# A decoder step on eight cores: the gated projection starts with four weight pieces on half of the input's columns

### What is the reference?

```python
p = x @ w_in                                   # columns [q | k | v | a | g], each 1024 wide
u = a * sigmoid(g)                             # the gated part (GLU)
A = dilated_attention(q, k, v)                 # 8 heads x 128, three dilations combined
c = silu(layer_norm(causal_depthwise_conv(u, w_dw, width=31) + b_dw))
z = concat([A, c]) @ w_out
h = layer_norm(alpha * x + z)                  # LayerNorm 1
y = layer_norm(alpha * h + relu(h @ w_up)**2 @ w_down)
```

### Which lines change?

The first four weight pieces (a and g of chunks 0 and 1) and the left 536 columns of the input are loaded in five groups of input tiles, each group's weights side by side for the four pieces; then the right 528 columns come in four groups, and pieces 4 and 5 follow. TensorE computes chunks 0 and 1 together, first on the left columns (two tiles of 264 and 272), then on the right (264 and 264), each time in all eight banks, input tile by input tile. Sigmoid and gate product follow that order, with a fourth `sig` buffer. Three taps follow the last gate product of chunk 1; the nine taps that stood between chunk 1's tiles are no longer there. In the output projection, the subtract and multiply steps of LayerNorm 1 are put one behind a product rather than two; its `hT` steps stay at two.

```diff
+XA = 536
+XT4 = [(0, 264), (264, 272), (536, 264), (800, 264)]
+FIRST = [(0, 4), (4, 8), (8, 12), (12, 14), (14, 16)]
...
         else:
-            drain(2)
+            drain(2 if todo and todo[0][0] == "hT" else 1)
...
-        half(0)
+        for g, (c0, c1) in enumerate(FIRST):
+            src = winF_d[:, c0 * 512:c1 * 512].rearrange("p (k n) -> p k n", k=4)
+            pool.h.dma_start(out=slots[:, 0:4, c0:c1, :].rearrange("p k c n -> p k (c n)"), in_=src) \
+                .then_inc(*M.up16("first%d" % g, "w"))
+            pool.h.dma_start(out=xo[:, c0:c1, 0:XA], in_=xoA_d[:, c0:c1, :]).then_inc(*M.up16("first%d" % g, "x"))
         for i in range(4):
-            xo_load(i)
-        half(1)
-        for i in range(4, 8):
-            xo_load(i)
-        for k in range(2, 6):
+            pool.h.dma_start(out=xo[:, 4 * i:4 * i + 4, XA:NX], in_=xoB_d[:, 4 * i:4 * i + 4, :]) \
+                .then_inc(*M.up16("second%d" % i, 0))
+        for k in range(4, 6):
             w_load(k)
...
-        for c in range(16):
-            for j in range(2):
-                pe.wait_ge("half%d%d" % (j, c // 8), 0)
-                pe.wait_ge("xo%d" % (c // 2), 0)
-                for ti, (t0, n) in enumerate(XT3):
-                    mm = pe.h.matmul(ps(3 * j + ti, n), slots[:, j, c, :], xo[:, c, t0:t0 + n],
-                                     start=(c == 0), stop=(c == 15))
...
+        for hf in range(2):
+            for c in range(16):
+                if hf == 0:
+                    pe.wait_ge("first%d" % [c0 <= c < c1 for c0, c1 in FIRST].index(True), "x")
+                else:
+                    pe.wait_ge("second%d" % (c // 4), 0)
+                for ch in range(2):
+                    for x in "ga":
+                        for ti in (2 * hf, 2 * hf + 1):
+                            t0, n = XT4[ti]
+                            b = FB[("gl", ch, ti, x)]
+                            if c == 0:
+                                take(b)
+                            mm = pe.h.matmul(ps(b, n), slots[:, 2 * ch + (x == "g"), c, :], xo[:, c, t0:t0 + n],
+                                             start=(c == 0), stop=(c == 15))
...
-        for ch in range(1, 8):
+        for ch in range(2, 8):
...
-                if ch:
-                    conv_taps(4 if ti == 1 and ch > 1 else 3, ch - 1 if ch < 3 or ch % 2 == 0 else ch - 2)
...
+            if (ch, ti) == (1, 3):
+                conv_taps(3, 1)
+            elif ch >= 2:
+                conv_taps(4 if ti == 1 else 3, ch - 1 if ch < 3 or ch % 2 == 0 else ch - 2)
```

More of the change, by code:

```diff
@@ L330, in front_banks @@
 def front_banks():
-    order = [("gl", ch, ti, x) for ch in range(1, 8) for ti in range(3) for x in "ag"]
+    order = [("gl", ch, ti, x) for ch in range(2, 8) for ti in range(3) for x in "ag"]
     order += [("k", h, t) for h in range(8) for t in range(5)]
@@ L339, in front_banks, with gl_tiles, gl_last @@
                 order += [("st", q, x) for q in range(3) for x in range(2)]
-    bank = {g: (6 + i) % 8 for i, g in enumerate(order)}
-    bank.update({("gl", 0, ti, x): ti + (3 if x == "g" else 0) for ti in range(3) for x in "ag"})
-    return bank
+    bank = {g: (2 + i) % 8 for i, g in enumerate(order)}
+    bank.update({("gl", ch, ti, x): 4 * ch + 2 * (x == "g") + ti % 2 for ch in range(2) for ti in range(4) for x in "ag"})
+    return bank
+def gl_tiles(ch):
+    return XT4 if ch < 2 else XT3
+def gl_last(ch):
+    return len(gl_tiles(ch)) - 1
 def slot_event(k):
     if k < 16:
-        return ("gl", k // 2, 2, "ag"[k % 2])
+        return ("gl", k // 2, gl_last(k // 2), "ag"[k % 2])
     if k < 24:
@@ L372, in _build @@
     xTP_d = din("xTP", [16, 128, NT])
-    xo_d = din("xo", [128, 16, NX])
+    xoA_d = din("xoA", [128, 16, XA])
+    xoB_d = din("xoB", [128, 16, NX - XA])
     xc_d = din("xc", [128, 16, NP])
     winP_d = din("winP", [40, 128, 2048])
+    winF_d = din("winF", [128, 4 * 2048])
     woutP_d = din("woutP", [16, 128, 2048])
@@ L458, in _build @@
     cacc = at("cacc", CV, [128, 8, CE], F32)
-    sig = [at("sig%d" % i, TMP + i * 1440, [128, 360], F32) for i in range(3)]
+    sig = [at("sig%d" % i, TMP + i * 1440, [128, 360], F32) for i in range(4)]
     kst = [at("kst%d" % i, TMP + i * 1376, [128, 344], F32) for i in range(4)]
@@ L507, in _build @@
     FB = front_banks()
+    GL = [(ch, 2 * hf + i) for hf in range(2) for ch in range(2) for i in range(2)] \
+        + [(ch, ti) for ch in range(2, 8) for ti in range(3)]
     ATT = att_order()
@@ L520, in cls, with sig_of @@
         return ap.rearrange("p (x r) -> p r x", r=16)
+    def sig_of(ch, ti):
+        return sig[2 * ch + ti % 2 if ch < 2 else ti]
     def w_view(sl):
@@ L526, in pool_front @@
     def pool_front(pool):
-        def half(hf):
-            for j in range(2):
[L529 to L535, removed]
         def w_load(k):
@@ L695, in group @@
             mm.then_inc(*M.up("pj", *event))
-        for c in range(16):
-            for j in range(2):
-                pe.wait_ge("half%d%d" % (j, c // 8), 0)
-                pe.wait_ge("xo%d" % (c // 2), 0)
-                for ti, (t0, n) in enumerate(XT3):
-                    mm = pe.h.matmul(ps(3 * j + ti, n), slots[:, j, c, :], xo[:, c, t0:t0 + n],
-                                     start=(c == 0), stop=(c == 15))
[L704 to L708, removed]
-        for ch in range(1, 8):
+        for hf in range(2):
[13 more added lines that the diff above has]
+                                             start=(c == 0), stop=(c == 15))
+                            if c == 15:
+                                mm.then_inc(*M.up("pj", "gl", ch, ti, x))
+                                held[b] = ("sg" if x == "g" else "u", ch, ti)
+        for ch in range(2, 8):
             for ti, (t0, n) in enumerate(XT3):
@@ L893, in act_front @@
         act.h.mul(out=lnA, in_=lnT[:, 0:2, :], mul=ALPHA).then_inc(*M.up("lnA", 0))
-        for ch in range(8):
-            for ti, (t0, n) in enumerate(XT3):
-                act.wait_ge("pj", "gl", ch, ti, "g")
-                if ch:
-                    act.wait_ge("u", ch - 1, ti)
-                act.h.activation(out=sig[ti][:, :n], in_=ps(FB[("gl", ch, ti, "g")], n), func=AF.Sigmoid) \
-                    .then_inc(*M.up("sg", ch, ti))
+        for ch, ti in GL:
+            t0, n = gl_tiles(ch)[ti]
+            act.wait_ge("pj", "gl", ch, ti, "g")
+            if ch < 2:
+                if ti >= 2:
+                    act.wait_ge("u", ch, ti - 2)
+            elif ch == 2:
+                act.wait_ge("u", 1, 3)
+            else:
+                act.wait_ge("u", ch - 1, ti)
+            act.h.activation(out=sig_of(ch, ti)[:, :n], in_=ps(FB[("gl", ch, ti, "g")], n), func=AF.Sigmoid) \
+                .then_inc(*M.up("sg", ch, ti))
         for h in range(8):
@@ L1012, in tap @@
                 else:
-                    dve.wait_ge("u", ch, 2)
+                    dve.wait_ge("u", ch, gl_last(ch))
                 if ch >= 2:
@@ L1059, in dve_front @@
         dve.h.memset(Vs_new[:, :, 128:129], 1.0).then_inc(*M.up("ms", 3))
[L1060 to L1074, removed]
-                    conv_taps(4 if ti == 1 and ch > 1 else 3, ch - 1 if ch < 3 or ch % 2 == 0 else ch - 2)
+        for ch, ti in GL:
+            t0, n = gl_tiles(ch)[ti]
+            pa, sgi = banks[FB[("gl", ch, ti, "a")]], sig_of(ch, ti)
+            lo, hi = 2 if ti == 0 else t0, min(t0 + n, 1056)
+            dve.wait_ge("pj", "gl", ch, ti, "a")
+            dve.wait_ge("sg", ch, ti)
+            mul = dve.h.tensor_tensor(out=u_ext[:, ch, lo - 2:hi - 2], in0=pa[:, lo - t0:hi - t0],
+                                      in1=sgi[:, lo - t0:hi - t0], op=ALU.mult)
+            if ti == gl_last(ch):
+                dve.h.tensor_tensor(out=u_ext[:, ch, 1084:1092], in0=pa[:, 1056 - t0:1064 - t0],
+                                    in1=sgi[:, 1056 - t0:1064 - t0], op=ALU.mult)
+                mul = dve.h.tensor_tensor(out=u32[:, ch, :], in0=pa[:, 1026 - t0:1064 - t0],
+                                          in1=sgi[:, 1026 - t0:1064 - t0], op=ALU.mult)
+            mul.then_inc(*M.up("u", ch, ti))
+            if (ch, ti) == (1, 3):
+                conv_taps(3, 1)
+            elif ch >= 2:
+                conv_taps(4 if ti == 1 else 3, ch - 1 if ch < 3 or ch % 2 == 0 else ch - 2)
         conv_taps(999, 5)
@@ L1829 @@
     winP = np.ascontiguousarray(w_in0.reshape(16, 128, 40, 128).transpose(2, 1, 0, 3)).reshape(40, 128, 2048)
+    first = winP[WSEQ[:4]].reshape(4, 128, 16, 128).transpose(1, 0, 2, 3)
+    winF = np.ascontiguousarray(np.concatenate([first[:, :, c0:c1].reshape(128, -1) for c0, c1 in FIRST], axis=1))
     tile_x = lambda a: np.ascontiguousarray(a.T.reshape(16, 128, -1).transpose(1, 0, 2))
@@ L1840 @@
         ctx = x_prompt[b, 0:NP] if half == 1 else np.zeros((NP, D), np.float32)
+        xo = tile_x(np.concatenate([ctx[NP - 32:], xres], axis=0))
         ck = cache_k[0, c].reshape(2048, 1024)
```

(4 more changed lines are left out.)

### Where does the old version spend its time?

How to read it: one execution, slowest core, us unless ns; L and a number is a source line. 1 busy time by engine, 2 the same in 40 slices (tenths; PEclk the granted TensorE clock), 3 DMA queues, 4 the chain that set the end, 5 groups by cost and what they waited for, 6 DMA issues and landing times.

```text
span 1592.9 us, 32304 instructions; the slowest of 8 cores (1583.5 to 1592.9 us)
## 1 busy us (share of the span) xinstructions
PE 1510.2 (95%) x12216; PEld 1130.3 (71%) x12216; DVE 945.5 (59%) x1334; ACT 520.6 (33%) x1064; POOL 330.8 (21%) x310
## 2 busy tenths in 40 slices
PE   3799999999979999999999999999999999999986
PEld 1466556888647678778778687686786877865775
DVE  0499999899826534973545444454454444442774
ACT  0001222342667622464114033051240420402566
POOL 2010000000012023422033051240420512301342
PEclk9999999999979999999999999999999999999998
DMA  9786785346489972635445645646557444593122
GB/s 132 120 132 107 151 160 119 91 105 120 82 133 159 166 154 56 130 83 110 85 75 99 120 81 93 120 91 114 93 92 130 82 81 78 106 176 66 52 84 81
DMA packets 80759, 171.75 MB, mean 108 GB/s; under 512 B 25520, under 2 KB 59728, under 8 KB 71392
## 3 DMA queue, kind: packets, MB, share of 16 engines
q0 software_dynamic: 38288, 114.53, 43.8%
q1 hardware_dynamic: 42320, 55.15, 14.2%
HBM read 260.80 MB, written 40.19 MB: 189 GB/s over the span
## 4 chain that ended last, share of the span: by engine, by line
PE 82%; DMA 7%; DVE 4%; ACT 3%; issue 3%; POOL 1%; DVEq 0%; ACTq 0%; POOLq 0%; SPq 0%
PE psum L1412 25%; PE psum L694 24%; PE psum L1332 12%; PE psum L1331 12%; PE psum L1339 5%; DMA slots<-winP 3%; DMA vc<-cvP 3%; DVE acc L1625 2%; DMA v<-vscr 1%; ACT cB L889 1%; DVE acc L1598 1%; DVE acc L1718 1%; ACT acc L1569 1%; PE psum L786 1%; DMA xr<-xTP 1%
## 5 line engine op out<-in xcount | busy, mean ns | idle before, releaser
L1412 PE MATMUL psum<-hid,raw 128*128 128x344 bf16 x2688 | 393.3, 309 | 1.6 <-ACT hid L1540 1.6
L1412 PEld LDWEIGHTS psum<-hid,raw 128*128 128x128 bf16 x2688 | 262.9, 98 | 130.3 <-issue 1.9
L1024 DVE SCALAR_TENSOR_TENSOR cacc<-u_ext,pch_s,cacc 128x1062 f32<-128x1062 bf16 x210 | 264.6, 1317 | 1.0
L694 PE MATMUL psum<-xo_s,slots 128*128 128x344 bf16 (+2 forms) x1440 | 217.5, 314 | 5.7 <-DMA slots<-winP 5.7
L1711 DVE TENSOR_TENSOR acc<-psum,acc 128x344 f32<-128x344 f32 x240 | 124.0, 517 | 153.1 <-PE psum L1412 153.1
L694 PEld LDWEIGHTS psum<-xo_s,slots 128*128 128x128 bf16 x1440 | 141.7, 99 | 81.3 <-issue 6.5
L1529 ACT COPY tmp<-psum 128x516 f32<-128x516 f32 x72 | 42.0, 584 | 370.1 <-PE psum L1332 370.1
L1241 POOL TENSOR_TENSOR ln_Q<-ln_Q,tmp 128x172 f32<-128x172 f32 (+5 forms) x105 | 93.6, 895 | 169.1 <-ACT tmp L1563 89.1
L1279 POOL TENSOR_TENSOR raw<-raw 128x2048 bf16<-128x2048 bf16 x24 | 97.7, 4072 | 135.5 <-DVE X L1655 135.5
L542 POOL DMA_DIRECT2D slots<-winP x38 | 20.2, 545 | 387.0 <-PE psum L694 353.3
L1535 ACT ACTIVATE tmp<-tmp 128x516 f32<-128x516 f32 x96 | 60.5, 630 | 93.6 <-DVE tmp L1681 60.9
(11 more groups left out here) (201 smaller groups left out, 2696.9 us busy)
## 6 DMA issues: line engine op xcount, KB each, us to landing
raw<-wupP POOLq DMA_DIRECT2D x32, 1024.0 KB, 8.6
raw<-wdnP POOLq DMA_DIRECT2D x28, 1024.0 KB, 8.6
slots<-winP POOLq DMA_DIRECT2D x38, 512.0 KB, 10.8
wo<-woutP POOLq DMA_DIRECT2D x16, 512.0 KB, 19.8
ks<-ck SPq DMA_DIRECT2D x8, 1020.0 KB, 10.6
vs<-cv SPq DMA_DIRECT2D x8, 1020.0 KB, 15.7
xo_s<-xo POOLq DMA_DIRECT2D x8, 532.0 KB, 25.0
koutT<-kst SPq DMA_DIRECT2D x24, 172.0 KB, 4.5
```

The source lines that it names most:

```text
L694: mm = pe.h.matmul(out, l, r, start=(i == 0), stop=(i == n - 1))
L1024: dve.h.scalar_tensor_tensor(out=o, in0=i_, scalar=pch[:, ch, j:j + 1], in1=o, op0=ALU.mult, op1=ALU.add).then_inc(*M.up("tap", ch, j))
L1412: mm = pe.h.matmul(ps(b, n), w[:, (1, 0, 3, 2)[2 * h2 + f2], j % 2, p, :], hid[(4 * blk + p) % 5][:, f2, t0:t0 + n], start=(k == 0), stop= ...
```

### What were the times without the change?

| | before |
|---|---|
| time, median of 3 runs | 1593.02 us (1592.31 to 1595.13) |
| profiled execution, its own time | 1593.93 us |
| its span on the slowest core | 1592.9 us |
| TensorE busy | 1510.2 us (95%) |
| VectorE busy | 945.5 us (59%) |
| convolution taps on VectorE (L1024) | 264.6 us in 210 operations, mean 1317 ns |
| front products on TensorE, 256 columns (L694, x576) | 63.9 us busy, 0.111 us each |

### What was expected?

TensorE with its transfers and VectorE with its taps bound the kernel: TensorE gains about 11 us but gives 4 back at the statistics to VectorE's 7 us, LayerNorm 1 adds nothing; 1586.5 us, between 1581 and 1593.

### Faster or slower?

Change in run time: -0.35%.

| | before | after |
|---|---|---|
| time, median of 7 runs | 1593.14 us | 1587.44 us |
| ratio after / before | | 0.9965 (95% interval 0.995 to 0.9981) |
| profiled execution, its own time | 1593.93 us | 1587.09 us |
| its span: slowest core, median of the 8 cores | 1592.9, 1588.6 us | 1586.0, 1579.0 us |
| TensorE busy | 1510.2 us | 1510.7 us |

The account below looks back on a forecast made before the run.

Parts of the forecast that it names:

- The cap that the forecast put on the gain: Up to the LayerNorm sums: VectorE is full, so it gains only 7 us where TensorE gains about 11 us.
- the nothing that it put for LayerNorm 1: LayerNorm 1's spread steps: counted as no gain, since TensorE loses 2 us there.
- TensorE gains 11 us: At the start: chunk 2 begins at about 58 us, after pieces 4 and 5, instead of 69 us; gain about 11 us.
- the way to a slower kernel: Loading: transfer rate a fifth lower, TensorE's clock falls in gaps, first tap at 67 us, time 1598 us; slower 0.10.
- TensorE gives 4 us back: At the statistics products: TensorE waits for VectorE's LayerNorm sums and gives 4 us back.
- the forecast's own three terms for VectorE: First tap at about 59, not 60.5 us; chunk 1's gate products, about 2 us, done before; about 3.5 us less idle.

Follow-up runs that it names:

- the repeat on another chip: The whole changed kernel, unaltered, timed again on one chip with the loading order alone, against the kernel before: 0.9962 (0.9947 to 0.9976).

### Why was the prediction right?

The forecast was 1586.5 us, between 1581 and 1593, and 1587.44 us was measured. The direction and the mechanism at the start were right. The cap that the forecast put on the gain was wrong, and so was the nothing that it put for LayerNorm 1; these two errors went opposite ways, and that the time came within 1 us of the forecast is luck.

**The main cause.** TensorE's first 55 us are bound by transfers, and the new order gives it more to multiply with the bytes that have landed. Before, it waited for weight pieces 2 and 3 until 51.8 us with only chunk 0 done; now chunks 0 and 1 are almost done when the last input lands at 48.8 us. Chunk 2's first sigmoid moved from 71.0 to 58.0 us (medians of the eight cores), and these 13 us reached the output projection whole (its first sum moved from 565.8 to 552.5 us). That is one profiled execution of each kernel, the profiled pair below; on another chip the same event came at 70.3 and 70.4 us in two kernels with the old start and at 59.5 and 59.3 us in two with the new one, a gain of 10.8 to 11.1 us. With the new loading order alone, without the LayerNorm 1 part, the kernel took 0.9915 of its time before (0.9892 to 0.9939) on one chip and 0.9937 (0.9912 to 0.9962) on another. That part also regroups the first products, adds a `sig` buffer and moves taps; these were not run apart.

**TensorE gains 11 us: right.** It gained 13.0 us in the profiled pair and 10.8 to 11.1 us on another chip. The sum expected the last input at 52 us and weight pieces 4 and 5 at 58 us; they came at 48.8 and 55.0 us, and at 49.8 to 50.3 and 55.9 to 56.5 us in the four other profiled executions with the new order. The fear that smaller pieces move more slowly and that the clock falls in the gaps, which was the way to a slower kernel, did not come true: from 10 to 55 us the transfers moved 155 GB/s on average in both kernels, and over the first 60 us the granted clock was 0.97 after and 0.89 before (slowest cores). The new loads write pieces of 512 to 1,072 bytes that are contiguous in a partition. The Trainium skill's "DMA: Bandwidth & Descriptors" (Specifications) puts the least transfer for line rate at 512 B; the trace agrees as far as it goes, since nothing smaller was tried.

**VectorE caps the gain at 7 us, and TensorE gives 4 us back: wrong, and this is the step that failed.** The prediction took VectorE for full up to the statistics because the page's slices show nines and because it waited only 1.4 us there. But a queue that arrives just in time may be paced by the one that it waits for. VectorE's additions of squares wait for ScalarE, which makes the squares in between its evictions of TensorE's products; in the kernel before these were nine short waits, 8.7 us in all and 7.7 us of it during the v products, in a row that the prediction did not read. Six more operations on VectorE in the kernel before, 8.15 us of its time, did not move its last sum of squares (408.4 us with and without them, on one chip). So the whole gain passed, and nothing was given back: the last sum came 12.9 us earlier in the profiled pair and 10.8 us earlier on the other chip. By an estimate from these rows the forecast's own three terms for VectorE, 7 us, were about right, and the missing term is the waits, which fell from 8.7 to 2.2 us: 7 + 6.5 is 13.5 us, where 10.8 to 12.9 us were measured. The three terms were not measured apart. There is a cap, only higher: in the changed kernel the same six operations delay the last sum by 7.0 us and make TensorE wait 4.4 us at the statistics. TensorE and VectorE are now nearly even, so a still earlier start should gain little without less work on VectorE; that was not tried.

**LayerNorm 1's spreading counts as nothing: wrong by some 3 us.** The forecast argued that TensorE loses only 2 us there and so has little to win. The spreading made TensorE lose more: in the profiled pair the output projection grew from 123.5 to 126.7 us. Alone, in the kernel before, it made the stage 127.1 us long and the median core 3.3 us slower; with it taken out of the changed kernel the stage took 123.4 us. Each step keeps VectorE for 2.3 to 2.65 us. Two behind one round of products make one long delay, and the rounds after it, which hold no such step, absorb most of it: in the profile before, TensorE's last products waited 3.9 us in all for VectorE's sums, against 8.2 us in the profile after. One behind each round makes a round of two products last 4.96 us on VectorE, of which TensorE waits 1.3 us. The last step also comes four rounds later, so that four rounds without a step are left before the next statistics, where there were eight; TensorE now waits 3.1 us for VectorE's sums there, where it had no such wait before.

**The sum.** 13 us at the start less 3.3 us in the projection are, rounded, the 9.6 us by which the median core's span fell (1588.6 to 1579.0 us) in the profiled pair; in the repeat on another chip the median core fell by 7.4 us (1590.6 to 1583.2 us on average). The time fell by 5.7 us because it is that of the slowest core: it stood 4.3 us above the median core in the profiled execution before and 7.0 us above it after. Over all executions that the ratios count, this distance was 3.4 to 7.3 us (mean 4.6) for the kernel before on two chips, and 3.6 to 8.7 us (mean 6.0) with the whole change, so much of it varies from one execution to the next; whether the change adds to it is open. The forecast applied its terms to the slowest core without a word on this.

### What carries over to other kernels?

When a start is bound by transfers, count the products that the landed bytes allow: loading half of the columns with twice the weights gave 11 to 13 us here for the same bytes. Before calling an engine the cap because it arrives just in time, add up its short waits upstream and ask who paces them; extra work on it, in the kernel before, shows its room directly. Spreading an engine's steps evenly helps only where each round has room for its step; a burst followed by light rounds can be cheaper.

### What did the runs show of the hardware that was not expected?

The attention stage of one program differs much between cores: from the last swish to the first sum of the output projection the eight cores took 113.9 to 122.4 us in one execution of the changed kernel, and 110.7 to 124.3 us over all profiled executions here. In that execution the granted clock of the stage was 0.96 on the core with 113.9 us and 0.93 on the one with 122.4 us, so part of each stage ran at the lower of the two levels (1.2 GHz); whether the clock causes the spread or follows the waits was not tried. The stages behind the projection differ by only 2.5 us (898.6 to 901.1 us).
